# Latent attention heads: mask of query blocks 2 and 3 moved from PE products to POOL additions in SBUF, their softmax scaling from POOL to DVE

## What was changed

`toep_far` is a new SBUF buffer for two heads, laid over `xs_lo`. For heads 2 to 15 POOL adds `mask` of blocks 2 and 3 to the head's bias there (`mask_far`), a step ahead; PE leaves out the mask products of these blocks, and DVE's minimum reads the masked bias. For all heads DVE scales blocks 3 and 2, right behind the reciprocal, and POOL only block 1. DVE's `invert` moves from the beginning of a step to between the minima of blocks 0, 1 and those of blocks 2, 3; ACT's `normalise_first` moves to between its exponents of blocks 0, 1 and 2, 3.

```diff
--- before.py
+++ after.py
@@ -122,6 +122,9 @@
         pt = sb("pt", [P, 3, CAUSAL], F32, pt_m)
         pt_m.close()
         xs_hi = sb("xs_hi", [P, DM * T], F32R)
+        far_m = ExitStack()
+        toep_far = sb("toep_far", [P, 2, 7 * P], F32, far_m)
+        far_m.close()
         xs_lo = sb("xs_lo", [P, DM * T], F32R)
         raw = sb("raw", [P, 2, SLOT])
         v_m = ExitStack()
@@ -197,6 +200,10 @@
             at = s * T + (h % 8) * DH
             return a_v[:, 1 - h // 8, at:at + DH]
 
+        def far_block(h, i):
+
+            return toep_far[:, h % 2, (i - 2) * 3 * P:(4 * i - 5) * P]
+
         def own(h):
 
             return slice((h % 2) * DH, (h % 2) * DH + DH)
@@ -241,6 +248,7 @@
 
         raw_full = [sem("raw_full0"), sem("raw_full1")]
         raw_ahead = sem("raw_ahead")
+        far_done, nrm_far_done = sem("far_done"), sem("nrm_far_done")
         hi_done, lo_done = sem("hi_done"), sem("lo_done")
         unit_done = sem("unit_done")
         id_in, tab_in, small_in, sink_in = sem("id_in"), sem("tab_in"), sem("small_in"), sem("sink_in")
@@ -555,16 +563,35 @@
 
                 par = h % 2
                 pool.wait_ge(rinv_done, h + 1)
-                for i in reversed(range(1, NB)):
-                    at = prob[par][:, OFF[i]:OFF[i] + (i + 1) * P]
-                    nc.gpsimd.tensor_scalar(at, at, rinv[:, par, i:i + 1], None, ALU.mult).then_inc(nrm_done, 1)
+                at = prob[par][:, OFF[1]:OFF[2]]
+                nc.gpsimd.tensor_scalar(at, at, rinv[:, par, 1:2], None, ALU.mult).then_inc(nrm_done, 1)
+
+            def mask_far(h):
+
+
+                if h == 2:
+
+                    pool.wait_ge(unit_done, U_A2 + H)
+                    pool.wait_ge(mask_done, 3)
+                pool.wait_ge(toep_full[h % 2], 16 * (h // 2 + 1))
+                for i in (2, 3):
+                    if h >= 4:
+
+                        pool.wait_ge(neg_done, 4 * (h - 2) + i + 1)
+                    n = (i + 1) * P
+                    nc.gpsimd.tensor_tensor(far_block(h, i), toep[:, h % 2, T - n:T],
+                                            mask[:, OFF[i] - P:OFF[i] - P + n].bitcast(F32), ALU.add)\
+                        .then_inc(far_done, 1)
 
             normalise(0)
+            mask_far(2)
             normalise(1)
             q_part(H - 1)
             for k in range(2, H + 1):
                 if k > 2:
                     normalise(k - 1)
+                if k + 1 < H:
+                    mask_far(k + 1)
                 if k in (12, 14):
                     split_lo_half(S_AO, k // 14)
             for n in range(S_AO + 1, S_F0 + 2):
@@ -817,11 +844,12 @@
                     for i in rows:
                         c0 = P if i == 1 else 0
                         n = (i + 1) * P
-                        if i:
+                        masked = i == 1 or (i > 1 and k < 2)
+                        if masked:
                             nc.tensor.matmul(ps[:, b, c0:c0 + n], ident_r[:, :], mask[:, OFF[i] - P:OFF[i] - P + n],
                                              start=True, stop=False)
                         last = mm3(ps[:, b, c0:c0 + n], q_hi[:, k, i * P:(i + 1) * P],
-                                   q_lo[:, k, i * P:(i + 1) * P], cT_hi[:, 0:n], cT_lo[:, 0:n], i == 0, True)
+                                   q_lo[:, k, i * P:(i + 1) * P], cT_hi[:, 0:n], cT_lo[:, 0:n], not masked, True)
                     last.then_inc(lg_done, 1)
 
             def turn(h):
@@ -837,9 +865,12 @@
                     if h == 0 and s == 0:
 
                         pe.wait_ge(qa_done, H + 2)
-                    if s in (1, 2):
-
-                        pe.wait_ge(nrm_done, 3 * h + 4 - s)
+                    if s == 2:
+
+                        pe.wait_ge(nrm_far_done, 2 * h + 2)
+                    if s == 1:
+
+                        pe.wait_ge(nrm_done, h + 1)
                     if s == 0:
 
                         pe.wait_ge(nrm0_done, h + 1)
@@ -1318,9 +1349,9 @@
                     act.wait_ge(o_done, (h - 3) // 2 + 1)
                 nc.scalar.copy(pt[:, h % 3, 0:4 * P], ps[:, 3, :]).then_inc(pt_copied[0], 1)
 
-            def exponents(k):
+            def exponents(k, blocks):
                 par = k % 2
-                for i in range(NB):
+                for i in blocks:
                     at = prob[par][:, OFF[i]:OFF[i] + (i + 1) * P]
 
                     act.wait_ge(neg_done, 4 * k + i + 1)
@@ -1341,8 +1372,8 @@
 
             for j in range(4):
                 value(j)
-            exponents(0)
-            exponents(1)
+            exponents(0, range(NB))
+            exponents(1, range(NB))
             normalise_first(0)
             for j in range(4, 8):
                 value(j)
@@ -1352,10 +1383,12 @@
                     heads_hi(k // 2 - 2)
                 if k < H + 2:
                     turned_fore(k - 2)
+                if k < H:
+                    exponents(k, (0, 1))
                 if k <= H:
                     normalise_first(k - 1)
                 if k < H:
-                    exponents(k)
+                    exponents(k, (2, 3))
                 if k in (10, 13):
                     split_late(S_AO, k // 13, H // 4)
             for half in range(2):
@@ -1746,21 +1779,26 @@
                 nc.vector.tensor_scalar(mask[:, OFF[i] - P:OFF[i] - P + n], work[:, OFF[i] - P:OFF[i] - P + n],
                                         TAKEN / 2, BIG, ALU.is_ge, ALU.mult).then_inc(mask_done, 1)
 
-            def lowest(k):
+            def lowest(k, blocks):
                 par = k % 2
-                if k == 0:
+                if k == 0 and blocks[0] == 0:
 
                     dve.wait_ge(ql_done, H - 1)
 
                 dve.wait_ge(toep_full[par], 16 * (k // 2 + 1))
-                for i in range(NB):
+                for i in blocks:
                     n = (i + 1) * P
                     b, c0 = ((0, 0), (0, P), (1, 0), (2, 0))[i]
+                    bias = toep[:, par, T - n:T]
+                    if i >= 2 and k >= 2:
+
+                        dve.wait_ge(far_done, 2 * (k - 2) + i - 1)
+                        bias = far_block(k, i)
 
                     dve.wait_ge(lg_done, 3 * k + b + 1)
                     nc.vector.tensor_tensor_reduce(
                         out=prob[par][:, OFF[i]:OFF[i] + n], in0=ps[:, b, c0:c0 + n],
-                        in1=toep[:, par, T - n:T], scale=1.0, scalar=3e38, op0=ALU.add, op1=ALU.min,
+                        in1=bias, scale=1.0, scalar=3e38, op0=ALU.add, op1=ALU.min,
                         accum_out=low[:, par, i:i + 1]).then_inc(neg_done, 1)
 
             def turned_rear(h):
@@ -1782,19 +1820,26 @@
                 dve.wait_ge(exp_done, 4 * h + 4)
                 nc.vector.reciprocal(rinv[:, h % 2, :], rsum[:, h % 2, :]).then_inc(rinv_done, 1)
 
-            lowest(0)
-            lowest(1)
+                dve.wait_ge(rinv_done, h + 1)
+                for i in (3, 2):
+                    at = prob[h % 2][:, OFF[i]:OFF[i] + (i + 1) * P]
+                    nc.vector.tensor_scalar(at, at, rinv[:, h % 2, i:i + 1], None, ALU.mult).then_inc(nrm_far_done, 1)
+
+            lowest(0, range(NB))
+            lowest(1, range(NB))
             invert(0)
             q_scale(H - 1, 3, 1)
             for k in range(2, H + 3):
-                if k <= H:
-                    invert(k - 1)
                 if k >= 4 and k % 2 == 0:
                     heads_lo(k // 2 - 2)
                 if k < H + 2:
                     turned_rear(k - 2)
                 if k < H:
-                    lowest(k)
+                    lowest(k, (0, 1))
+                if k <= H:
+                    invert(k - 1)
+                if k < H:
+                    lowest(k, (2, 3))
 
             def out_proj(u0, e, bias):
                 with dve.Fori(0, 2) as i:
```

## What the kernel has to compute

```python
logits = jnp.einsum('bqhr,bqkr->bhqk', qlb, kv) * (R ** -0.5)       # R = 128
bias = rel_bias[rel_bucket(t_pos[None, :, None] - idx)]             # one per distance and head
logits = logits + jnp.transpose(bias, (0, 3, 1, 2))
logits = jnp.where(valid[:, None], logits, -jnp.inf)
p = jax.nn.softmax(logits, axis=-1)
o = jnp.einsum('bhqk,bqkr->bqhr', p, kv)
o = jnp.einsum('bthr,hrd->bthd', o, w_uv)
```

## The kernel as it stood

| | |
|---|---|
| time, median of 3 runs | 1150.78 us (1150.71 to 1150.88) |
| profiled execution: own time | 1150.38 us |
| profiled execution: span | 1148.6 us |
| PE busy | 1134.5 us, 99% of the span |
| POOL busy | 590.8 us, 51% |
| DVE busy | 496.7 us, 43% |
| ACT busy | 443.2 us, 39% |
| granted PE clock | 0.998 of full speed |
| POOL tensor_scalar of L560 (heads' scaling), mean of 256, 384 and 512 elements | 1.248 us |
| POOL tensor_tensor of L500, 1,024 elements, mean | 2.318 us |

### One profiled run, no edit

One profiled execution on the slowest core, in us unless ns is written; L12 is line 12 of the kernel. 1 busy time (PEld: TensorE's weight loads), 2 busy tenths in 40 slices (PEclk: granted clock), 3 DMA queues, 4 the chain that ended last, 5 costly groups with the idle time before them and its releaser, 6 DMA issues.

```text
span 1148.6 us, 15735 instructions
## 1 busy us (share of the span) xinstructions
PE 1134.5 (99%) x5542; PEld 927.8 (81%) x5542; DVE 496.7 (43%) x874; ACT 443.2 (39%) x827; POOL 590.8 (51%) x325
## 2 busy tenths in 40 slices
PE   7999999999999999999999999999999999999997
PEld 5777887778888888888888887788888888888887
DVE  6489956633634434431111366455443443420001
ACT  5353267743332332322222477544233233232332
POOL 4427757953544544534554487654454454444441
PEclk9999999999999999999999999999999999999999
DMA  7442312223233233324433333133323323223231
GB/s 242 159 138 73 129 37 56 74 74 111 74 110 102 81 110 91 91 82 129 148 103 113 100 96 74 38 88 96 110 73 110 103 80 110 82 80 94 83 100 74
DMA packets 180531, 112.45 MB, mean 98 GB/s; under 512 B 6300, under 2 KB 174551, under 8 KB 180488
## 3 DMA queue, kind: packets, MB, share of 16 engines
q1 hardware_dynamic: 179676, 110.45, 32.2%
q10 hardware_dynamic: 812, 1.45, 0.4%
HBM read 109.72 MB, written 8.45 MB: 103 GB/s over the span
## 4 chain that ended last, share of the span: by engine, by line
PE 94%; DVE 3%; POOL 1%; issue 1%; ACT 1%; DMA 0%; DVEq 0%; SPq 0%; ACTq 0%
PE ps L612 29%; PE ps L614 29%; PE ps L613 28%; PE ps L850 2%; PE ps L870 2%; DVE work L1716 1%; PE ps L621 1%; PE ps L1077 1%; PE ps L821 1%; POOL b_prob L595 1%; PE ps L1051 1%; DVE work L1698 0%; POOL w_lo L500 0%; DMA par_rows<-in_parameter_rows 0%; PE ps L1054 0%
## 5 line engine op out<-in xcount | busy, mean ns | idle before, releaser
L500 POOL TENSOR_TENSOR w_lo<-raw,w_hi 128x1024 fp32r<-128x1024 f32 (+1 forms) x198 | 454.4, 2318 | 477.5 <-ACT w_hi L1177 469.5
L612 PE MATMUL ps<-xs_hi,w_hi 128*128 128x512 f32 x960 | 377.2, 393 | 1.5 <-DVE x L1643 0.6
L613 PE MATMUL ps<-xs_lo,w_hi 128*128 128x512 f32 x960 | 373.7, 389 | 0.0
L614 PE MATMUL ps<-xs_hi,w_lo 128*128 128x512 f32 x960 | 373.6, 389 | 0.0
L1177 ACT CAST w_hi<-raw 128x1024 fp32r<-128x1024 f32 (+1 forms) x194 | 177.1, 962 | 434.9 <-PE ps L614 434.9
L612 PEld LDWEIGHTS ps<-xs_hi,w_hi 128*128 128x128 f32 x960 | 180.2, 188 | 42.4 <-issue 2.2
L613 PEld LDWEIGHTS ps<-xs_lo,w_hi 128*128 128x128 f32 x960 | 180.2, 188 | 37.8 <-issue 1.0
L614 PEld LDWEIGHTS ps<-xs_hi,w_lo 128*128 128x128 f32 x960 | 180.2, 188 | 37.7
L612 PE MATMUL ps<-act_hi,w_hi 128*128 128x512 f32 (+1 forms) x374 | 141.6, 378 | 0.0
L614 PE MATMUL ps<-act_hi,w_lo 128*128 128x512 f32 (+1 forms) x374 | 140.9, 377 | 0.0
L613 PE MATMUL ps<-act_lo,w_hi 128*128 128x512 f32 (+1 forms) x374 | 140.8, 377 | 0.0
(11 more groups left out here) (191 smaller groups left out, 1254.2 us busy)
## 6 DMA issues: line engine op xcount, KB each, us to landing
raw<-in_ffn_w_gate_up SPq DMA_DIRECT2D x88, 512.0 KB, 4.5
raw<-in_ffn_w_down SPq DMA_DIRECT2D x32, 384.0 KB, 3.4
raw<-in_ffn_w_down SPq DMA_DIRECT2D x32, 320.0 KB, 3.9
raw<-in_a_w_in SPq DMA_DIRECT2D x19, 512.0 KB, 4.9
bias_toep<-bias_row SPq DMA_DIRECT2D x4, 1024.0 KB
toep<-bias_toep SPq DMA_DIRECT2D x16, 256.0 KB, 2.6
raw<-in_a_w_out SPq DMA_DIRECT2D x8, 512.0 KB, 4.2
raw<-in_b_w_in SPq DMA_DIRECT2D x8, 512.0 KB, 5.1
```

What stands on the lines that cost most here:

```text
L500: nc.gpsimd.tensor_tensor(pieces(w_lo, n)[half], pieces(raw, n)[half], pieces(w_hi, n)[half].bitcast(F32), ALU.subtract)\
L612: nc.tensor.matmul(dst, wh, xh, start=start, stop=False, **kw)
L613: nc.tensor.matmul(dst, wh, xl, start=False, stop=False, **kw)
L614: return nc.tensor.matmul(dst, wl, xh, start=False, stop=stop, **kw)
```

## On the chip

The edit cost 0.61% of the run time.

The changed kernel takes 1157.88 us (median of 4 runs, 1157.30 to 1157.93) against 1150.74 us before (4 runs, 1150.51 to 1150.88): 7.1 us slower, ratio 1.0061, 95% interval [1.0049, 1.0073]. The forecast was 1152.0 us with a range of 1148.8 to 1156.0, so the time lies outside it, on the slow side.

A forecast was written before the change was run, and what follows sets the result against it. The prediction took PE as the bound: 5.6 us of products removed against about 6.5 us of waits for DVE gave +0.9 us, centred at +1.2 for possible DVE-POOL slowing: 1152.0 us, range 1148.8 to 1156.0.

The forecast's parts named there:

- What bounds the stretch: 180 to 200 us: PE is the bound, busy for all 20.00 us; POOL and DVE count only where PE waits.
- the products at 5.6 us: Heads 2 to 15: two mask products of 0.40 us together leave PE in each head, 5.6 us less.
- The path: Every second head's turn: PE waits for DVE's scalings, behind the low half, two pt copies, minima and the reciprocal.
- The size of that wait: Every second head's turn: PE waits about 1.0 us for DVE's scalings, which take about 0.7 us a head.
- such a slowing: DVE's scalings and POOL's work may slow each other and lengthen each wait; the centre moves from +0.9 to +1.2 us.
- seven equal waits less 5.6 us: Sum over the heads: 7 waits of 1.0 us, about 6.5 as some fall in the first, less 5.6: +0.9 us.
- The rival of a faster kernel: Every second head: PE waits only 0.5 us, 2.1 us back, 1148.7 us; faster by over 0.2% had chance 0.14.

## Afterwards

### Why the prediction was wrong

**The main cause.** The change made PE wait for DVE. In the first six pairs of heads the turn of every second head waits 1.2 to 1.8 us for DVE's scalings, which costs more than the left-out products give: a regular pair, from the turn of one even head to that of the next, goes from 9.51 to 9.90 us. The last pair goes from 9.64 to 13.90 us, as there the scalings also meet long instructions of POOL and ACT. All seven pairs together take 6.9 us more, out of 7.5 between the two traced executions (7.1 between the medians). With the scalings moved to DVE in the same new order, but all mask products back on PE and nothing added on POOL, the kernel was still 5.2 us slower than before.

**What bounds the stretch: right for the kernel before, but by a thin margin.** The forecast took PE as the bound, as it is busy for all of 180 to 200 us, and so put the products at 5.6 us. That holds for the kernel before, but with the products left out and nothing else changed only 2.6 of the 5.6 us came off (1148.05 us): PE then waited about 0.5 us, in several heads, for POOL's third scaling. A PE busy for 100% says that it is the pace, not by how much it leads the next engine.

**The path: right.** The forecast said that DVE's scalings, behind the low half, the copies and the first minima, would hold the turn of every second head, and the trace shows that wait in all seven of these turns.

**The size of that wait: too small.** It was put at 1.0 us and is 1.41. The scalings start 3.23 us after the turn before them where 3.09 had been worked out, and end after 4.27 instead of 3.84. The first 0.14 comes with the low half of the value product (DVE's `heads_lo`), which starts 0.93 us after the turn instead of 0.74: DVE's scalings delay the last minimum of the head before, ACT's last exponent ends later, and the cast of the value product stands behind it. The other 0.3 is the scalings themselves, 1.04 us where 0.7 to 0.75 had been taken from three similar instructions that ran while POOL was idle. Here POOL's own scaling starts 0.06 us later, on the same semaphore, and takes 1.22 us, where beside another form of DVE's scaling it took 0.92. That it slows DVE's scalings in turn is likely and not shown, as no run has the plain form without it. The forecast named such a slowing and gave it 0.3 us in all; the 0.3 stands in each pair. A pair grows by less than the wait says, 0.39 us and not 1.41 less 0.8: the half with the wait goes from 3.36 to 4.32 us, and the half behind it from 6.14 to 5.58, which is 0.16 more off than its two products were put at. With all mask products on PE that half was also 0.15 shorter behind a wait (5.99), so this part isn't the products. The forecast amounts to 0.2 us a pair, so the regular pairs missed by 0.2 each.

**The step that failed: the seven pairs were taken as alike.** The sum was seven equal waits less 5.6 us. Steps 12 to 14 also hold weight halves of the output projection, one long instruction each on POOL and on ACT, which the forecast left out. The last pair takes 4.0 us more than a regular one; 1157.9 less these 4.0, an estimate, is 1153.9 us, inside the range. Three things add up there, the first two told apart by runs, the third read from the trace:
- POOL's half (2.38 us) was running when DVE's scalings started, and these took 2.56 us instead of 1.04: 1.5 us. With ACT's half out of the way, the last pair took 11.42 us, just these 1.5 over a regular one.
- ACT's half (1.04 us) stands ahead of the cast that DVE's low half needs. With POOL's halves moved behind its additions, the last pair took 10.85 us, 0.95 over a regular one.
- Both together made PE's loads wait 3.81 us, and about half a microsecond after that wait the granted clock fell to 0.50, the 1.2 GHz level: from the turn (226.53 us) to the next value product (231.40) 4.87 us against 3.28 in a regular pair (184.46 to 187.74), 1.6 us. In the traced execution of either kernel with a half moved, the clock stayed at 1.00.

1.5 + 0.95 + 1.6 is about the 4.0 us by which this pair exceeds a regular one.

The second pair was unlike the others as well, 10.33 us: an addition of POOL was still running when DVE's scalings started, and they took 1.46 us instead of 1.04. With no additions on POOL they took 1.04 us and that pair was a regular one.

**Why the halves did so little harm before.** POOL scaled all three blocks itself, so its half only stood in its own queue, and the pair was 0.13 us longer (9.64 against 9.51 us). In the changed kernel DVE's scalings are of a kind that waited for POOL, so every long POOL instruction became a possible wait of DVE. The Trainium skill, SBUF — State Buffer, section Who interferes with whom, says that DVE's plain tensor_scalar can take a port pair that it shares with GpSimd, that the pair is held for a whole instruction, and that the form which also writes its accumulator can't take it. The traces agree: beside the same half the plain form took 2.56 us for both scalings and ended 0.83 us after POOL's instruction, and the form that also writes a sum took its usual 0.74 and 0.61. It was no gain as a whole, as it is slower where nothing collides (a pair of 10.41 us, 1159.0 us in all).

**The rival of a faster kernel** (a wait of only 0.5 us) needed DVE to reach the scalings sooner. With the low half moved behind them the wait was still 1.22 us: the reciprocal also stands behind minima that wait for this step's first logits, up to 0.7 us in that trace. DVE is busy for 16.3 us of 20, so it is this order rather than its load that keeps the wait; no run moved the reciprocal itself. Moving the low half still gave 5.1 us (1152.74 us), four of them in the last pair, since the late cast no longer reached the scalings.

What stays open is when the clock falls: a wait of 2.85 us was not followed by the half clock in one kernel, while one of 2.86 us went with it in another. Each trace is of one execution. With POOL's halves moved, the executions of one and the same kernel lie at 1154.2 to 1154.5 us (mean granted clock 0.998 to 0.999) and at 1155.4 to 1155.8 us (0.997), about as far apart as the half clock costs. So whether the clock falls may differ from one execution to the next. This isn't shown: with ACT's half moved, executions at 0.999 and at 0.997 took the same time, 1156.2 to 1156.4 us. Nor did a run move DVE's reciprocal without the scalings, so what the new order costs by itself is not known.

### What to carry to other kernels

Before work is moved to an engine with idle time, follow that engine's list in order from the event that frees it to the one that the bottleneck waits for; its busy share says nothing of that. Then look for the steps of the loop that aren't like the others: one long instruction on a neighbour, put there because it did no harm, can cost more than all regular steps. And a bottleneck that is 100% busy may lead the next engine by a few tenths of a microsecond, which caps what can be won by relieving it alone.

### What the runs showed of the hardware

- DVE's plain tensor_scalar in SBUF (512 and 384 elements, f32) took 1.04 us for the two when POOL started a tensor_scalar 0.06 us later, and 2.56 us when a POOL tensor_tensor of 1,024 elements had started 0.65 us before. It took 1.46 us when two POOL tensor_tensor of 384 and 512 elements ran until 0.62 us after its start. With a sum written as well they took 0.74 and 0.61 us in both situations.
- POOL's scaling of 256 elements took 1.22 us beside the plain form and 0.92 us beside the summing one.
- After PE's loads had waited 3.81 us the granted clock fell to 0.50 in the turn behind, whose ten loads took 1.52 us instead of 1.07; it was 0.50 around a wait of 2.86 us too, and after waits of 2.35 and 2.85 us in two other kernels it stayed at 1.00, each in one traced execution.
